# The first expert's token rows by products with the selection matrix in SBUF, and a weight ring of 18 chunks

**Profiler page.** How to read it: one execution, slowest core, us unless ns; L and a number is a source line. 1 busy time by engine, 2 the same in 40 slices (tenths; PEclk the granted TensorE clock), 3 DMA queues, 4 the chain that set the end, 5 groups by cost and what they waited for, 6 DMA issues and landing times.

```text
span 1349.5 us, 23987 instructions
## 1 busy us (share of the span) xinstructions
PE 1336.8 (99%) x8381; PEld 1237.5 (92%) x8381; DVE 1058.7 (78%) x1657; ACT 811.7 (60%) x1218; POOL 133.9 (10%) x137
## 2 busy tenths in 40 slices
PE   9999999999999999999999999999999999999997
PEld 8999989999999999999999899997888888888886
DVE  6769879876666664456698799758999999999987
ACT  5466577435333333343666684358888888888885
POOL 3200012002000000001000030021012002022010
PEclk9999999999999999999999999999999999999999
DMA  7533354445444444444433544588999999999991
GB/s 259 180 122 97 109 172 140 147 144 177 148 145 140 140 144 144 145 139 146 154 101 110 166 147 148 172 342 320 409 395 396 407 392 372 397 388 373 399 354 61
DMA packets 83547, 298.27 MB, mean 221 GB/s; under 512 B 9600, under 2 KB 11136, under 8 KB 83456
## 3 DMA queue, kind: packets, MB, share of 16 engines
q1 hardware_dynamic: 77904, 278.19, 58.1%
q0 software_dynamic: 5408, 18.72, 4.6%
q10 hardware_dynamic: 144, 0.14, 0.0%
HBM read 285.50 MB, written 11.51 MB: 220 GB/s over the span
## 4 chain that ended last, share of the span: by engine, by line
PE 91%; DVE 4%; DMA 2%; ACT 1%; SPq 0%; issue 0%; POOL 0%; DVEq 0%; POOLq 0%
PE ps L1503 19%; PE ps L1505 18%; PE ps L1504 18%; PE ps L1835 10%; PE ps L1839 10%; PE ps L1836 10%; DMA raw<-w_mix 2%; DVE wlo L949 1%; PE ps L1603 1%; PE ps L1871 1%; PE ps L1666 1%; PE ps L1579 1%; DVE whi L955 1%; PE ps L1619 1%; PE ps L1826 1%; ACT whi L556 0%
## 5 line engine op out<-in xcount | busy, mean ns | idle before, releaser
L949 DVE TENSOR_TENSOR wlo<-raw,whi 128x1024 fp32r<-128x1024 f32 x230 | 284.3, 1237 | 128.5 <-ACT whi L556 119.9
L1029 DVE TENSOR_TENSOR mwlo<-mraw,mwhi 128x1024 fp32r<-128x1024 f32 x290 | 343.5, 1219 | 31.3 <-ACT mwhi L556 26.3
L556 ACT ACTIVATE whi<-raw 128x1024 fp32r<-128x1024 f32 (+1 forms) x208 | 216.9, 1045 | 201.6 <-DMA raw<-w_mix 125.0
L556 ACT ACTIVATE mwhi<-mraw 128x1024 fp32r<-128x1024 f32 x290 | 303.8, 1061 | 56.9 <-PE ps L1839 54.2
L1503 PE MATMUL ps<-xuh,whi 128*128 128x336 f32 x576 | 183.2, 318 | 1.0 <-DVE xul L960 0.8
L1504 PE MATMUL ps<-xul,whi 128*128 128x336 f32 x576 | 181.3, 315 | 0.0
L1505 PE MATMUL ps<-xuh,wlo 128*128 128x336 f32 x576 | 181.2, 315 | 0.0
L1503 PE MATMUL ps<-xnh,whi 128*128 128x336 f32 (+1 forms) x544 | 174.4, 321 | 0.7 <-DVE wlo L949 0.7
L1505 PE MATMUL ps<-xnh,wlo 128*128 128x336 f32 (+1 forms) x544 | 170.7, 314 | 0.0
L1504 PE MATMUL ps<-xnl,whi 128*128 128x336 f32 (+1 forms) x544 | 170.7, 314 | 0.0
L1835 PE MATMUL ps<-mwhi,xeh 128*128 128x512 f32 x384 | 152.7, 398 | 0.3 <-ACT xeh L556 0.3
(11 more groups left out here) (332 smaller groups left out, 2563.3 us busy)
## 6 DMA issues: line engine op xcount, KB each, us to landing
mraw<-w_moe SPq DMA_DIRECT2D x292, 512.0 KB, 8.3
raw<-w_mix SPq DMA_DIRECT2D x159, 512.0 KB, 3.6
raw<-w_ffn SPq DMA_DIRECT2D x72, 512.0 KB, 3.5
tok_d<-xt POOLq DMA_DIRECT2D x6, 224.0 KB, 3.3
ysum_d<-zero POOLq DMA_DIRECT2D x3, 448.0 KB, 11.8
ysum<-ysum_d POOLq DMA_DIRECT2D x3, 448.0 KB, 10.2
o_y<-nt SPq DMA_DIRECT2D x8, 160.0 KB, 1.9
kc<-kc_in POOLq DMA_DIRECT2D x2, 512.0 KB, 6.4
```

Source lines behind the costliest of these rows:

```text
L556: return nc.scalar.activation(out, in_, ACT.Copy)
L949: v.tensor_tensor(wlo[c % RING][:, :, :], raw[c % RING][:, :].rearrange("p (k n) -> p k n", n=P), f32(whi[c % RING][:, :, :]), ALU.subtrac ...
L1029: v.tensor_tensor(mwlo[q % MRING][:, :, :], mraw[q % MRING][:, :].rearrange("p (k n) -> p k n", n=512), f32(mwhi[q % MSPLIT][:, :, :]), AL ...
```

**Timings so far.**

| | before |
|---|---|
| time, median of 3 runs (range) | 1351.9 us (1351.34 to 1352.54) |
| span of the profiled execution | 1349.5 us |
| TensorE busy | 1336.8 us (99%) |
| VectorE busy | 1058.7 us (78%) |
| ScalarE busy | 811.7 us (60%) |
| split of a weight chunk, high part, ScalarE (mean) | 1061 ns |
| split of a weight chunk, low part, VectorE (mean) | 1219 ns |
| DMA, mean over the span | 221 GB/s |
| granted TensorE clock, all 40 slices | 0.9 or more of full speed |

**Reference program.**

```python
def swiglu(h, w_gate, w_up, w_down):
    return (jax.nn.silu(h @ w_gate) * (h @ w_up)) @ w_down

def moe_ffn(h, w_router, b_router, w_gate, w_up, w_down):
    logits = (h @ w_router).astype(jnp.float32) + b_router.astype(jnp.float32)
    top_v, top_i = lax.top_k(logits, TOP_K)
    top_w = jax.nn.softmax(top_v, axis=-1)
    combine = jnp.sum(jax.nn.one_hot(top_i, N_EXPERTS, dtype=jnp.float32) * top_w[..., None], axis=-2)
    out = jnp.zeros_like(h)
    for e in range(N_EXPERTS):
        out = out + combine[..., e:e + 1].astype(h.dtype) * swiglu(h, w_gate[e], w_up[e], w_down[e])
    return out
# in layer 1: x += moe_ffn(rmsnorm(x)), then y = rmsnorm(x)
```

**Patch.** The rows of expert 0 no longer come by DRAM. TensorE multiplies the row tiles in SBUF with the selection matrix, in f32, which gives the chosen rows with features on the partitions: 24 products instead of a gather and eight transposes. The gather for a next round's expert 0 at the end of the loop goes, with its row numbers. VectorE builds the first selection matrix ahead of the steps for the softmax. The engines no longer wait for the number of rounds ahead of the loop; TensorE and ScalarE load it when they are in expert 1. The filler products behind the first row numbers go. The ring has 18 chunks, and nothing in its first filling waits for the rows of expert 0.

```diff
-MRING, MSPLIT, LEAD = 24, 8, 7
-N_OWN, N_EARLY = 2, 18
+MRING, MSPLIT, LEAD = 18, 8, 7
+N_OWN = 2
-N_WARM = (11, 11, 3, 22)
+N_WARM = (11, 11, 3)
...
-        mraw_at = [54272 + 4096 * i + (32768 if i >= N_EARLY else 0) for i in range(MRING)]
+        mraw_at = [54272 + 4096 * i for i in range(MRING)]
...
-                if j == N_EARLY:
-                    sy.wait_ge(pe_chunk, BASE[1] + N_MIX)
-                    sy.wait_ge(logits_mm, 1)
-                    sy.wait_ge(xe_loaded[0], 16)
                 sy.dma_start(mraw[j][:, :], w_moe[j]).then_inc(mraw_loaded[j], 16)
...
-            gather(0, 0)
             pool.wait_ge(rounds_ready, 1)
             n_rounds = pool.value_load(nit[0:1, 0:1], min_val=1, max_val=3)
             with pool.Fori(0, n_rounds) as r:
                 for e in range(NE):
-                    gather(e + 1, r)
+                    if e < NE - 1:
+                        gather(e + 1, r)
... ScalarE
-            act.wait_ge(rounds_ready, 1)
-            n_rounds = act.value_load(nit[0:1, 0:1], min_val=1, max_val=3)
-            first_sum = act.value_load(nit[0:1, 2:3], min_val=KD + 1, max_val=2 * (2 * KD) + KD + 1)
+            rounds = act.alloc_register("act_rounds")
+            act.reg_mov(rounds, 1)
...
+                    if e == 1 and j == 0:
+                        act.wait_ge(rounds_ready, 1)
+                        act.load(rounds, nit[0:1, 0:1])
... VectorE
             step(v.scalar_tensor_tensor(out=pm[rows, :], in0=ps[4][rows, 0:24], scalar=1.0, in1=f32(msk[rows, :]), op0=ALU.add, op1=ALU.mult))
-            step(row_numbers())
             select(0)
+            step(v.tensor_tensor(lg2[rows, :], oh2[rows, :], oh1[rows, :], ALU.subtract))
+            step(v.tensor_tensor(lg2[rows, :], lg2[rows, :], lg[rows, :], ALU.mult))
+            step(v.reciprocal(rt3[rows, :], rms3[rows, :]))
             step(v.tensor_reduce(dlt[rows, :], e3(lg2), AX, ALU.add))
             v.tensor_tensor(dlt[rows, :], dlt[rows, :], rt3[rows, :], ALU.mult).then_inc(top_gap, 1)
+            step(row_numbers())
... TensorE
+            products(KD - 2)
             pe.wait_ge(acc_done, (KD - 1) * 3 + KD - 2)
             by_tokens(acc3[:, :], e9[:, :])
             products(KD - 1)
             pe.wait_ge(sq_done, KD * 4)
             by_tokens(ssq[(KD - 1) % 2][:, :], e9[:, :], stop=True).then_inc(logits_mm, 1)
+            feature_rows(KD - 2)
             feature_rows(KD - 1)
...
             keep_clock(N_WARM[2])
-            for t in range(NT):
-                pe.wait_ge(sel_built, t + 1)
-                ins = mm(ps[7][:, 0:NR], sel[0:TR, t, :], rr[0:TR, NR * NE * t:NR * NE * t + NR], start=t == 0, stop=t == NT - 1)
-            ins.then_inc(idx_mm, 1)
-            keep_clock(N_WARM[3])
+
+            def chosen_rows(r):
+
+                for t in range(NT):
+                    pe.wait_ge(sel_built, r * (NT * NE) + t + 1)
+                    for k in range(KD):
+                        ins = mm(ps[5 + k // 4][:, P * (k % 4):P * (k % 4) + P], xt[0:TR, t, P * k:P * k + P], sel[0:TR, t, :].bitcast(F32),
+                                 start=t == 0 and k % 4 == 0, stop=t == NT - 1 and k % 4 == 3)
+                        if t == NT - 1 and k % 4 == 3:
+                            ins.then_inc(xt_mm, 1)
...
                 if e == 0:
                     pe.wait_ge(round_added, r + 1)
-                    turn_rows(0, 0, r)
-                    turn_rows(0, 1, r)
+                    chosen_rows(r)
+                    pe.wait_ge(counts_read, 1)
                 gate(0, 0)
                 if e == 0:
                     pe.wait_ge(cw_ready, r + 1)
                     slot_rows(0).then_inc(cw_mm, 1)
+                if e == 1:
+                    pe.wait_ge(rounds_ready, 1)
+                    pe.load(rounds, nit[0:1, 0:1])
...
                     down_by_halves(32)
-                    pe.wait_ge(sel_built, r * (NT * NE) + NT * (NE + 1))
                     pe.wait_ge(m_add, r * (2 * KD) + KD)
-                    slot_rows(0).then_inc(idx_mm, 1)
```

More of the change, by code:

```diff
@@ L295, in build_step @@
         top_gap, top_exp, mask_ready = sem("top_gap"), sem("top_exp"), sem("mask_ready")
-        pos_mm, rounds_ready = sem("pos_mm"), sem("rounds_ready")
+        pos_mm, rounds_ready, counts_read = sem("pos_mm"), sem("rounds_ready"), sem("counts_read")
         sel_built, idx_mm, idx_ready = sem("sel_built"), sem("idx_mm"), sem("idx_ready")
@@ L503, in slots_of @@
             def slots_of(e):
-                return bass.IndirectOffsetOnAxis(ap=idx[:, e % NE:e % NE + 1], axis=0)
+                return bass.IndirectOffsetOnAxis(ap=idx[:, e:e + 1], axis=0)
             def idle(n):
@@ L512, in gather @@
                 pool.wait_ge(idx_ready, r * NE + (e + 1))
-                if e:
-                    idle(e - 1)
+                idle(e - 1)
                 pool.wait_ge(tok_written, 16 * (2 * NT + 1))
                 pool.indirect_dma_start(xe[e % 2][:, :], None, tok_d[:, :], slots_of(e)).then_inc(xe_loaded[e % 2], 16)
-            gather(0, 0)
             pool.wait_ge(rounds_ready, 1)
@@ L545, in _ @@
                 idle(23)
-                pool.wait_ge(pool_passed, r * 25 + 24)
+                pool.wait_ge(pool_passed, r * 24 + 23)
                 idle(24)
-            pool.wait_ge(xe_loaded[0], n_rounds * (16 * NE // 2) + 16)
             pool.wait_ge(kv_out_done, 16 * 10)
@@ L916, in expert @@
                                          scale=scales[:, 2 * e:2 * e + 1]).then_inc(ye_hi if last else ye_done, 1)
-            with act.Fori(0, n_rounds) as r:
+            with act.Fori(0, rounds) as r:
                 for e in range(NE):
                     expert(e, r)
+            first_sum = act.value_load(nit[0:1, 2:3], min_val=KD + 1, max_val=2 * (2 * KD) + KD + 1)
             for k in range(KD):
@@ L1347, in per_row @@
                 return t[rows, :].unsqueeze(2).to_broadcast([TR, NT, NE])
+            v.memset(c_a[:, :], 0.0).then_inc(round_added, 1)
             ve.wait_ge(rms3_done, 1)
@@ L1361, in _ @@
             step(v.tensor_scalar(oh2[rows, :], eq[rows, :], 1.0, None, ALU.is_equal))
-            step(v.tensor_tensor(lg2[rows, :], oh2[rows, :], oh1[rows, :], ALU.subtract))
-            step(v.tensor_tensor(lg2[rows, :], lg2[rows, :], lg[rows, :], ALU.mult))
-            step(v.reciprocal(rt3[rows, :], rms3[rows, :]))
             def select(e):
@@ L1379, in both_scales, with row_index @@
                 return v.tensor_reduce(scales[:, 2 * e:2 * e + 2], ps[7][:, 1:5].rearrange("p (s n) -> p s n", n=2), AX, ALU.add)
[L1381 to L1387, removed]
+            def row_index(e):
+                v.tensor_tensor(idx[:, e:e + 1], ps[7][:, 0:1], dump[:, :], ALU.add).then_inc(idx_ready, 1)
             ve.wait_ge(pos_mm, 1)
             step(v.scalar_tensor_tensor(out=pm[rows, :], in0=ps[4][rows, 0:24], scalar=1.0, in1=f32(msk[rows, :]), op0=ALU.add, op1=ALU.mult))
-            step(row_numbers())
             select(0)
+            step(v.tensor_tensor(lg2[rows, :], oh2[rows, :], oh1[rows, :], ALU.subtract))
+            step(v.tensor_tensor(lg2[rows, :], lg2[rows, :], lg[rows, :], ALU.mult))
+            step(v.reciprocal(rt3[rows, :], rms3[rows, :]))
             step(v.tensor_reduce(dlt[rows, :], e3(lg2), AX, ALU.add))
             v.tensor_tensor(dlt[rows, :], dlt[rows, :], rt3[rows, :], ALU.mult).then_inc(top_gap, 1)
+            step(row_numbers())
             ve.wait_ge(pos_mm, 2)
-            step(v.tensor_reduce(cnt[rows, :], ps[0][rows, 0:8], AX, ALU.max))
-            slot_rows(0, 0)
+            v.tensor_reduce(cnt[rows, :], ps[0][rows, 0:8], AX, ALU.max).then_inc(counts_read, 1)
+            ve.wait_ge(counts_read, 1)
             step(v.tensor_scalar(c_a[rows, :], cnt[rows, :], float(SLOTS), None, ALU.is_gt))
@@ L1416, in _ @@
             v.tensor_tensor(cols4[:, :, :, 4], per_row(rt3), f32(cols4[:, :, :, 3]), ALU.subtract).then_inc(cw_ready, 1)
-            v.memset(c_a[:, :], 0.0).then_inc(round_added, 1)
             ve.wait_ge(rounds_ready, 1)
@@ L1440, in expert @@
                         ve.wait_ge(cw_mm, r + 1)
+                        row_index(0)
                         both_scales(0).then_inc(cw_ready, 1)
@@ L1445, in expert @@
                         else:
-                            ve.wait_ge(idx_mm, r * NE + (e + 1))
+                            ve.wait_ge(idx_mm, r * (NE - 1) + e)
                         select(e + 1)
                     if e < NE - 1 and j == 6:
-                        slot_rows(e + 1, r)
+                        ve.wait_ge(idx_mm, r * (NE - 1) + (e + 1))
+                        both_scales(e + 1)
+                        row_index(e + 1)
                     if j in (7, 15, 27):
@@ L1479, in expert @@
                                            in1=f32(yeh[:, 0:512]), op0=ALU.mult, op1=ALU.subtract).then_inc(ye_lo, 1)
-                    slot_rows(NE, r)
                     for m in range(KD):
@@ L1753, in _ @@
```

(18 more changed lines are left out.)

**After the run.** New time over old: 0.9983, so close to no change.

| | before | after |
|---|---|---|
| time, median of 20 runs each | 1351.53 us | 1349.74 us |
| ratio of the times (95% interval) | | 0.9983 (0.9977 to 0.9989) |
| span of the profiled execution | 1349.5 us | 1347.5 us |
| TensorE busy | 1336.8 us | 1334.7 us |

The medians lie 1.8 us apart. By the ratio the kernel is faster by 0.17%, or 2.3 us with an interval of 1.5 to 3.1 us (1351.53 times the ratio's distance from 1).

A forecast was written before the change was run, and what follows sets the result against it. The prediction took the start of expert 0, held by waits on DRAM, as the bound, with TensorE busy without gaps behind it. Sum: 1351.9 - 2.1 - 0.2 + 0.3 = 1349.9 us, range 1348.8 to 1351.6.

The forecast's parts named there:

- TensorE has no gaps behind expert 0's start, so only an earlier start counts: From the transposes at 918.41 on, TensorE is busy without gaps; only an earlier start of expert 0 shortens the run.
- The products cost 5.6 us and end about 916.5: Expert 0's rows on TensorE: 24 f32 products, 48 instructions, start about 910.9, take some 5.6 us, end near 916.5.
- The products alone would give 3.3 us, but ScalarE and VectorE leave 2.1: First gate product: 3.3 us earlier by the products alone; copy table and chunk 4 splits cut the gain to 2.1 us.
- The small products at the end are worth 0.2 us: End of the kernel: three small products go, 0.39 us with latency, worth 0.2 us.
- TensorE's load of the round count inside expert 1 gives back 0.3 us: Inside expert 1: TensorE's load of the round count may return 0.3 us, added to the time.
- A ring of 18 does not starve, as the queue shrinks with it: Weight loads: queue shrinks with the ring, so no landing is late; the opposite, 0.5 us late per expert, gives about 1354 us.

**Why the prediction was right, and where it missed.**

**The main cause.** Before, expert 0's rows were written to DRAM, gathered and transposed, and the first product with a low part of them started 15.98 us after the last addition to the attention layer's output. On that way stood 3.77 us for the last write to land and 4.41 us for the gather, both in the chain of waits. With the rows made by products in SBUF no DMA is left in that chain there, and the product starts after 13.62 us. These 2.36 us, and 0.30 us at the end where three small products fell away, are the whole difference between the two traces, 2.66 us; the timed runs give 2.3 us (1.5 to 3.1). The shorter ring has no part in it that could be measured: alone on the kernel before it gave a ratio of 0.9999 (0.9989 to 1.0008) and left the start at 15.97 us. A part of the diff that is easily overlooked may have a share in the 2.36 us: TensorE now does three transposes for the row tiles behind the router's products instead of among them, and the scale of the rows for the router started 2.27 us instead of 2.55 us after that addition. This, the products, the selection matrix built earlier and ScalarE's later load of the round count were not run apart from one another, so the share of each stays open.

**TensorE has no gaps behind expert 0's start, so only an earlier start counts.** Right for this change. From that product to expert 7's last one took 415.06 us before and 415.05 us after. It does not hold for any earlier start: with the rows taken ahead of weight chunk 4 the product came another 0.96 us earlier, and the stretch behind it grew by 0.89 us.

**The products cost 5.6 us and end about 916.5.** Right. The 48 instructions took 5.52 us, 0.115 us each. They start 6.59 us and end 12.1 us after that addition, where 6.4 and 12.0 were forecast. Each of the 24 products shows as two instructions in the trace, 0.23 us together. "FP8 and Floating Point Precision" of the Trainium skill, under TensorE Precision Notes, says that true FP32 takes four passes through the array. The trace agrees, by an estimate from its rows: the products in reduced precision (fp32r) ahead of it start 0.147 us apart at 320 columns, which scaled by the columns is 0.059 us at 128, a quarter of 0.23.

**The products alone would give 3.3 us, but ScalarE and VectorE leave 2.1.** Right in mechanism, and this step made the forecast. ScalarE has to load its copy table and split weight chunk 4 ahead of the rows. It ended the table 10.6 us after that addition and the split 11.7 us after it (10.8 and 11.85 forecast). VectorE ended its split of that chunk at 13.0 us (13.15 forecast). Two runs show that this chain, not the products, sets the start: with a third of the products left out it stayed at 13.63 us, and with the rows ahead of chunk 4 it fell to 12.66 us. The latter is 15.98 - 12.66 = 3.3 us less than before, which is what the products alone were forecast to give. "ScalarE: Activation LUTs" of the Trainium skill, under What ACT_TABLE_LOAD costs, gives about 1283 ns for such a load. The trace agrees with 1.28 us for each of the three in this stretch. The section adds a drain of about 1380 ns; the trace shows none, as the copy table starts and ends within 0.02 us of its neighbours. The gain was undersized by 0.26 us, in part by a slip: the table's end before, 915.71, less 0.8 and plus 0.2 is 915.1 us and not the 915.3 that the forecast went on with. On the same scale it was measured at 904.50 + 10.63 = 915.13.

**The small products at the end are worth 0.2 us.** Right in kind; it was 0.30 us.

**TensorE's load of the round count inside expert 1 gives back 0.3 us.** This step failed; it gives back nothing. The 0.3 us was worked out from no row. The load stands behind the first four chunks of expert 1, and the timeline of the changed kernel has no gap there:

```profile
975.84 0.39 PE L1841 MATMUL ps<-mwhi,xel 128*128 128x512 f32 x1
976.07 0.39 PE L1837 MATMUL ps<-mwhi,xeh 128*128 128x512 f32 x1
976.30 0.39 PE L1838 MATMUL ps<-mwlo,xeh 128*128 128x512 f32 x1
```

**A ring of 18 does not starve, as the queue shrinks with it.** The outcome held, the reason only in small part. The median time for a chunk to land, from 940 to 1000 us, went from 11.7 to 10.8 us, and over all chunks from 8.3 to 8.5 us. If the six buffers that went had only held chunks in the queue, at TensorE's pace of 415.05 / 288 = 1.44 us a chunk, the landing would have fallen by up to 8.6 us. What held is the other half of the step: the longest landing of that stretch, 12.0 us, stayed inside the estimated 14.5 us between a buffer's release and its split, and TensorE waited for no chunk. Why the queue kept its length was not tried, nor a ring of 24 with the products, as some of its last six buffers lie over the row tiles that the products read.

The misses together are small, and all on one side: 2.0 us forecast, 2.66 us in the traces. That 1349.9 us lies within 0.2 us of the measured median is partly luck, as the forecast starts from a median of three runs, 1351.9 us, where 20 runs gave 1351.53 us.

**What to carry to other kernels.**

When a wait on DRAM leaves the critical path, the gain ends at the next arrival, so follow each operand of the waiting product back on every engine before taking the wait as the gain: here 1 us hung on one weight chunk split ahead of the rows. In-order queues carry a reordering on: taking the rows first brought the start forward by 0.96 us, and all but 0.1 us of it was lost again in the traces, 0.64 us at a selection matrix queued on VectorE some 12 us later. A stretch of products that looks too long may be what keeps TensorE's clock up, as one trace here suggests, so look at the granted clock before and after trimming it.

**What the runs showed of the hardware.**

TensorE's granted clock fell behind two short pauses inside an otherwise busy kernel. With the products for two of the three row tiles only, TensorE stood idle for 2.00 us and then 0.57 us; the granted clock was 0.50 of full speed from 919 to 922 us, the lower of its two levels, and products of 512 columns ran 0.43 us apart instead of 0.23. The pause of 1.40 us and the 0.33 us behind it in the kernel before left the clock up: it was granted at 1.00 from 917 to 925 us. "TensorE: Matmul & The Clock Gate" of the Trainium skill, under What's actually happening, has two levels, 1.2 and 2.4 GHz. The trace agrees: stretches were granted 0.50 or, away from the changes between them, 1.00.
